# A split first weight unit, fewer loads ahead of it, and three pieces of small work in other places

**Profiler page.** The page is one execution under the profiler, slowest core; times in us unless marked ns, Lnnn a source line. Parts: engine busy times, 40 slices in busy tenths (PEclk is TensorE's granted clock), DMA queues, the critical chain, the costliest instruction groups (busy, mean ns, idle before and its releaser), DMA issues.

```text
span 2273.5 us, 42779 instructions
## 1 busy us (share of the span) xinstructions
PE 2182.4 (96%) x17102; PEld 2078.6 (91%) x17102; DVE 1563.0 (69%) x2161; ACT 1131.0 (50%) x1453; POOL 250.8 (11%) x342
## 2 busy tenths in 40 slices
PE   7999998999999999999999999999999999999998
PEld 7999998799999999999989998888889978888996
DVE  5876546665557776665487654698677759968775
ACT  4654444554355554544456443545565544455552
POOL 0012101022100000121040221000002300000220
PEclk8999998999999999999999999999999999999999
DMA  6457643266554444475544675444376544536662
GB/s 194 136 144 200 192 153 112 68 162 190 192 178 151 149 149 153 130 201 190 179 143 131 172 205 205 119 143 149 142 192 185 200 152 131 156 141 185 185 203 111
DMA packets 432655, 367.89 MB, mean 162 GB/s; under 512 B 20733, under 2 KB 404353, under 8 KB 432521
## 3 DMA queue, kind: packets, MB, share of 16 engines
q1 hardware_dynamic: 430744, 364.56, 52.3%
q0 software_dynamic: 1264, 0.71, 0.1%
q10 hardware_dynamic: 512, 0.72, 0.1%
HBM read 364.89 MB, written 1.05 MB: 161 GB/s over the span
## 4 chain that ended last, share of the span: by engine, by line
PE 74%; DVE 16%; ACT 5%; issue 3%; DMA 1%; SPq 0%; ACTq 0%; DVEq 0%
PE bank L532 68%; DVE weights_lo L2135 5%; DVE Z L2734 2%; ACT weights_hi L1592 2%; PE bank L563 1%; DVE rots L2324 1%; PE bank L1093 1%; PE bank L1125 1%; PE bank L1106 1%; DVE rots L2327 1%; DVE Q L2325 1%; DVE Q L2329 1%; PE bank L843 0%; DVE hT L2815 0%; DVE rots L2812 0%
## 5 line engine op out<-in xcount | busy, mean ns | idle before, releaser
L2135 DVE TENSOR_TENSOR weights_lo<-weights,weights_hi 128x2048 fp32r<-128x2048 f32 x343 | 809.7, 2363 | 415.2 <-ACT weights_hi L1592 413.1
L532 PE MATMUL bank<-h_hi,weights_hi 128*128 128x256 f32 x3520 | 1006.1, 286 | 23.5 <-DVE weights_lo L2135 11.5
L532 PE MATMUL bank<-h_lo,weights_hi 128*128 128x256 f32 x3520 | 990.4, 281 | 0.0
L532 PE MATMUL bank<-h_hi,weights_lo 128*128 128x256 f32 x3520 | 989.7, 281 | 0.0
L1592 ACT CAST weights_hi<-weights 128x2048 fp32r<-128x2048 f32 x343 | 654.2, 1909 | 488.3 <-PE bank L532 475.4
L532 PEld LDWEIGHTS bank<-h_hi,weights_hi 128*128 128x128 f32 x3520 | 670.0, 190 | 39.4 <-issue 20.5
L532 PEld LDWEIGHTS bank<-h_lo,weights_hi 128*128 128x128 f32 x3520 | 670.2, 190 | 2.0 <-issue 1.9
L532 PEld LDWEIGHTS bank<-h_hi,weights_lo 128*128 128x128 f32 x3520 | 669.6, 190 | 0.0
L532 PE MATMUL bank<-hid_hi,weights_hi 128*128 (+1 forms) x528 | 147.4, 279 | 0.0
L532 PE MATMUL bank<-hid_lo,weights_hi 128*128 (+1 forms) x528 | 147.4, 279 | 0.0
L532 PE MATMUL bank<-hid_hi,weights_lo 128*128 (+1 forms) x528 | 147.4, 279 | 0.0
(11 more groups left out here) (363 smaller groups left out, 2919.1 us busy)
## 6 DMA issues: line engine op xcount, KB each, us to landing
weights<-in_f_w_gu SPq DMA_DIRECT2D x176, 512.0 KB, 5.0
weights<-in_f_w_out SPq DMA_DIRECT2D x88, 512.0 KB, 4.2
weights<-in_w_up SPq DMA_DIRECT2D x88, 512.0 KB, 5.0
weights<-in_w_in SPq DMA_DIRECT2D x82, 512.0 KB, 4.6
weights<-in_c_w_qkv SPq DMA_DIRECT2D x72, 512.0 KB, 4.5
weights<-in_a_w_qkv SPq DMA_DIRECT2D x48, 512.0 KB, 4.6
weights<-in_w_down SPq DMA_DIRECT2D x44, 512.0 KB, 4.0
weights<-in_a_w_o SPq DMA_DIRECT2D x16, 512.0 KB, 4.2
```

The costliest lines, as they stand in the source:

```text
L532: mm = nc.tensor.matmul(out, x, y, start=(first and n == 0), stop=(last and n == 2), skip_group_check=True)
L2135: v_.tensor_tensor(w_lo[slot][:], raw[slot][:], w_hi[slot][:].bitcast(F32), ALU.subtract).then_inc(lo_ready, 1)
```

**Timings so far.**

| what | value |
|---|---|
| median of three runs | 2271.95 us (2270.88 to 2272.84) |
| span of the profiled execution | 2273.5 us |
| PE busy | 2182.4 us, 96% |
| DVE busy | 1563.0 us, 69% |
| ACT busy | 1131.0 us, 50% |
| granted TensorE clock, whole span | 0.980 |
| granted clock, 14.00 to 26.40 us | 0.80 |
| granted clock, 26.40 to 43.00 us | 0.74 |
| granted clock, 1136.00 to 1160.00 us | 0.86 |
| chain that ended last | PE 74%, DVE 16%, ACT 5%, issue 3%, DMA 1% |

**Task.**

```python
def rms_norm(x, g):
    return x * lax.rsqrt(jnp.mean(x * x, axis=-1, keepdims=True) + EPS) * g
...
for i in range(DEPTH):                       # DEPTH = 4
    h = rms_norm(x, attn_norm[i])
    x = x + mixer(h)                         # A, B, C, A
    x = x + swiglu(rms_norm(x, ffn_norm[i]), f_w_gu[i], f_w_out[i])
h = layer_norm(rms_norm(x, final_norm), ln_in_g, ln_in_b)
for l in range(DEPTH_2):                     # DEPTH_2 = 2
    h = layer_norm(ALPHA * h + token_mix(h, positions, ...), ln1_g[l], ln1_b[l])
    h = layer_norm(ALPHA * h + conv_ffn(h, ...), ln2_g[l], ln2_b[l])
...
def conformer_conv(u, dw_w, dw_b, ln_g, ln_b, w_pw):     # inside token_mix
    a, gate = jnp.split(u, 2, axis=-1)
    h = causal_dwconv(a * jax.nn.sigmoid(gate), dw_w, dw_b)
    return jax.nn.silu(layer_norm(h, ln_g, ln_b)) @ w_pw
...
def rope(x, positions):                      # inside token_mix: ang from the positions
    ang = positions[..., None] * inv_freq
    cos, sin = jnp.cos(ang), jnp.sin(ang)
```

**Change tried.** The first unit is loaded, rounded and split in two halves, with semaphores of their own. The rows that only the second stack needs are no longer among the first loads (`N_FIRST`), the rows are transposed ahead of x, ScalarE copies one of four pairs of x, and the transposes are framed by products without a reader (`WARM`). The loads of the second and third unit no longer wait for the rows, and the tables and other constants go out behind them. For the norms ahead of the first two mixers VectorE adds the eight tiles of squares to two, so that TensorE sums two instead of eight. `second` is called in the down projection of the third layer, behind the refill of the first unit, and uses another area. The four steps of the convolution norm and its split stand two half-units later.

```diff
+ADDED_BY_DVE = ((0, "attn_norm", 0), (1, "attn_norm", KT))
+ANGLES_IN = 2
+WARM = 8, 10
...
-M_CLN_AT = {24: 0, 26: 1, 28: 2, 30: 3}
-M_CLN_SPLIT = 32
+M_CLN_AT = {26: 0, 28: 1, 30: 2, 32: 3}
+M_CLN_SPLIT = 34
...
-        ang, turns, scr, red = (K[:, 1024 + T * i:1024 + T * (i + 1)] for i in range(4))
+        ang, turns, scr, red = (V[:, 4096 + T * i:4096 + T * (i + 1)] for i in range(4))
...
 PE, next_unit:
-                pe.wait_ge(lo_ready, u.index + 1)
+                if u.index:
+                    pe.wait_ge(lo_ready, u.index + 1)
+                else:
+                    pe.wait_ge(half_lo, 1)
...
 PE, tiles:
+                    if halved and j == k // 2:
+                        pe.wait_ge(lo_ready, 1)
...
 PE, start:
                 pe.wait_ge(ident_ready, 3)
+                for n in range(WARM[0]):
+                    nc.tensor.matmul(banks[7][:, 0:P], ident[:], ones[:], start=True, stop=True)
+                pe.wait_ge(rows_landed, 16 * len(row_loads(0)))
+                r = open_item(4)
+                close(nc.tensor.transpose(banks[4][:, 0:N_FIRST], prow1[0:N_FIRST, :], ident[0:N_FIRST, 0:N_FIRST]), r)
                 pe.wait_ge(x_landed, 16)
...
-                pe.wait_ge(rows_landed, 16 * len(row_loads(0)))
-                r = open_item(4)
-                close(nc.tensor.transpose(banks[4][:, 0:P], prow1, ident[:]), r)
...
-                for b in (5, 6):
-                    x = open_item(b)
-                    close(nc.tensor.matmul(banks[b][:, 0:P], ident[:], ident[:], start=True, stop=True), x)
-                    items["idle", b] = x
+                for n in range(WARM[1]):
+                    nc.tensor.matmul(banks[7][:, 0:P], ident[:], ones[:], start=True, stop=True)
...
 PE, norm_sums:
-                    if norm[0] in items["summed"]:
-                        pe.wait_ge(squares_added, count(squares_added, 2))
-                        tiles_left = range(2)
-                    else:
-                        pe.wait_ge(squares_ready, count(squares_ready, 4))
-                        tiles_left = range(KT)
+                    pe.wait_ge(squares_added, count(squares_added, 2))
                     s = open_item(7)
-                    close(stats(7, 0, sq, tiles_left), s)
+                    close(stats(7, 0, sq, range(2)), s)
...
 SP:
-                if n == 1:
-                    sp.wait_ge(rows_landed, 16 * len(row_loads(0)))
-                    for dst, name in ((tab, "c_tab"), (rotm, "c_rotm"), (invf, "c_invf")):
-                        sp.dma_start(dst[:], t[name]).then_inc(consts_landed, 16)
+                if n == SLOTS:
+                    for dst, src in ((tab, t["c_tab"]), (rotm, t["c_rotm"][:, 2, :]), (invf, t["c_invf"])):
+                        sp.dma_start(dst[:], src).then_inc(consts_landed, 16)
...
-                    load(u, u.loads)
+                    if u.index:
+                        load(u, u.loads)
+                    else:
+                        w = rows_of("a_w_qkv", 0)
+                        for a, b, landing in ((0, 4, half_landed), (4, 6, landed[0]), (6, 8, landed[0])):
+                            sp.dma_start(view(256)(raw[0])[:, a:b, :], w[:, a:b, 0:256]).then_inc(landing, 16)
...
 ACT, refills (and the same on DVE):
                 for u in head:
                     refill(u)
+                    if behind_first and u is head[0]:
+                        behind_first()
...
 ACT, ahead of the phases:
-            round_unit(0, 1)
+            x = items["start"][0][1]
+            done(x)
+            free(nc.scalar.copy(xT[:, 2:4, :], banks[x.bank][:].rearrange("p (m n) -> p m n", m=2)), x)
+            round_first(0)
...
 ACT, rms:
+                    if j == 1 and not late:
+                        round_first(1)
+                if not late:
+                    round_unit(1, 1)
                 for j in range(4):
                     s = slice(2 * j, 2 * j + 2)
                     fn(ordered(sq[:, s, :], False), ordered(xT[:, s, :], True), ACT.Square).then_inc(squares_ready, 1)
                 if late:
                     refill(late.pop())
                 else:
-                    round_unit(1, 1)
                     round_unit(2, 1)
...
 ACT and DVE, ffn:
-                refills((tag, "down"), True)
+                refills((tag, "down"), True, second if tag[1] == ANGLES_IN else None)
...
 DVE:
+            def add_squares():
+
+                n = count(squares_added, 2) - 1
+                dve.wait_ge(squares_ready, count(squares_ready, 4))
+                v_.tensor_tensor(sq[:, 0:4, :], sq[:, 0:4, :], sq[:, 4:8, :], ALU.add).then_inc(squares_added, 1)
+                dve.wait_ge(squares_added, n)
+                v_.tensor_tensor(sq[:, 0:2, :], sq[:, 0:2, :], sq[:, 2:4, :], ALU.add).then_inc(squares_added, 1)
...
 DVE, rms:
+                    if j == 2 and not late:
+                        rest_first(1)
+                first = not late
+                if first:
+                    rest(1, 2)
+                if tag in ADDED_BY_DVE:
+                    add_squares()
...
```

More of the change, by code:

```diff
@@ L130, in row_starts @@
     for name, rows in ROWS:
+        if name == "ln_in_g_2":
+            first, n = n, P
         at[name] = n
@@ L135, in row_starts @@
         n += len(B_ROWS)
-    return at, n
-ROW, N_ROWS = row_starts()
+    return at, first, n
+ROW, N_FIRST, N_ROWS = row_starts()
 ROW_TILES = -(-N_ROWS // P)
@@ L189, in build @@
         tab = sb("tab", [P, 6, T])
-        rotm = sb("rotm", [P, 3, P])
+        rotm = sb("rotm", [P, P])
         ident = sb("ident", [P, P])
@@ L307, in build @@
         landed = [sem(f"weights_landed{s}") for s in range(SLOTS)]
+        half_landed = sem("half_landed")
+        half_hi = sem("half_hi")
+        half_lo = sem("half_lo")
         hi_ready = sem("hi_ready")
@@ L534, in product, with tiles @@
                 return mm
-            def tiles(outs, w, cols, src, k=KT, gate=None):
+            def tiles(outs, w, cols, src, k=KT, gate=None, halved=False):
                 for j in range(k):
+                    if halved and j == k // 2:
+                        pe.wait_ge(lo_ready, 1)
                     if gate is not None:
@@ L610, in _ @@
             norm = [None]
-            items["summed"] = []
             def norm_sums():
                 if norm[0]:
-                    if norm[0] in items["summed"]:
-                        pe.wait_ge(squares_added, count(squares_added, 2))
-                        tiles_left = range(2)
-                    else:
-                        pe.wait_ge(squares_ready, count(squares_ready, 4))
-                        tiles_left = range(KT)
+                    pe.wait_ge(squares_added, count(squares_added, 2))
                     s = open_item(7)
-                    close(stats(7, 0, sq, tiles_left), s)
+                    close(stats(7, 0, sq, range(2)), s)
                     items[norm[0]] = [s]
@@ L655, in _, with rotation @@
             token_items = []
-            def rotation(r, x, m, n=2 * T, lo=0, hi=P, i=None):
+            def rotation(r, x, n=2 * T, lo=0, hi=P, i=None):
                 pe.wait_ge(bank_free[x.bank], x.free if i is None else i * x.step_free + x.free)
-                close(nc.tensor.matmul(banks[r.bank][lo:hi, 0:n], rotm[lo:hi, m, lo:hi],
+                close(nc.tensor.matmul(banks[r.bank][lo:hi, 0:n], rotm[lo:hi, lo:hi],
                                        pre[x.pre][lo:hi, 0:n], start=True, stop=True), r)
@@ L901, in attn_a @@
                     if n == 0:
-                        close(tiles(halves(x.bank), w, (0, P), h, gate=gate), x, u)
+                        close(tiles(halves(x.bank), w, (0, P), h, gate=gate, halved=i == 0), x, u)
                     for half in range(2):
@@ L1296, in between @@
                         r = open_item(2 + k % 2)
-                        rotation(r, it[M_TURNED[k]], 2, n=2 * T if k else T)
+                        rotation(r, it[M_TURNED[k]], n=2 * T if k else T)
                         rr.append(r)
@@ L1386, in _ @@
                     norm[0] = arg
-                    if arg[1] == "ffn_norm" or arg[0] % 3 != 1 and arg[0]:
-                        items["summed"].append(arg)
-                        count(squares_ready, 4)
+                    count(squares_ready, 4)
                 elif kind == "A":
@@ L1437, in _ @@
                             sp.dma_start(lamv[:, 2 * v + l, :], t[name][l:l + 1, :].to_broadcast([P, HD])).then_inc(lam_landed, 16)
-                if n == 2:
                     for (a, b, col) in ((0, P, Z_V), (P, P + 8, Z_WI)):
@@ L1520, in _ @@
                     added[1] += KT
-                    if arg in items["summed"]:
+                    if arg in ADDED_BY_DVE:
+                        added[2] += 2
+                    else:
                         add_squares()
@@ L1592, in round_unit, with round_first @@
                 nc.scalar.copy(w_hi[slot][:], raw[slot][:]).then_inc(hi_ready, 1)
```

(42 more changed lines are left out.)

**Effect.** Faster: a run takes 1.2% less time than it did.

The changed kernel takes 2244.9 us (median of four runs, 2242.02 to 2247.84) against 2272.39 us for the kernel before (2270.88 to 2275.44): 27.5 us less, a ratio of 0.9877 with a 95% interval from 0.9865 to 0.9889. The profiled execution has a span of 2245.6 us, against 2273.5 us; it is the slowest of the four. PE is busy for 2171.9 us (97%), DVE for 1565.2 us (70%), ACT for 1130.6 us (50%), and the granted clock over the span is 0.988 where it was 0.980.

The account below looks back on a forecast made before the run. The prediction took TensorE, busy for 96% of the span, to set the time. Its terms, 10 + 3.5 + 4.5 + 5 = 23 us saved, gave about 2249 us, with a range from 2239 to 2260 us.

Parts of the forecast that it names:

- Start: Kernel start: second weight unit near 20.5 us instead of 26.36 us, sums from 32 records to 8; counted as 10 us.
- the first product would hardly move: Kernel start: the very first product hardly moves, since the x transposes now stand behind the rows.
- Second mixer: Second mixer's sums cut from 3.86 us to about 1 us, VectorE's two additions hidden under weight rounding; counted as 3.5 us.
- Angles: Ahead of the last mixer: ScalarE's 8.06 us and TensorE's 4.4 us waits covered in a down projection; counted as 4.5 us.
- Convolution norm: Moving the sums gives back only VectorE's own holes, some 2.5 us in each of two mixers; counted as 5 us.
- The strongest way to the other side: Start gains nothing from shared DMA engines, angles starve TensorE of weights for 8 us: about 2278 us; slower had chance 0.03.

**Why the forecast came out right.**

The forecast was 2249 us, from 2239 to 2260 us, and faster with a chance of 0.92. The kernel takes 2244.9 us, 27.5 us less than before where 23 us less were forecast. **The main cause is that four pieces of small work no longer hold up TensorE or VectorE, and their gains add up.** Each was put alone into the kernel before: the loads of the second and third unit directly behind the first gave 6.5 us, the additions of squares on VectorE 6.5 us, the angles in the down projection 6.6 us, the convolution norm two half-units later 8.7 us. That is 28.3 us by sum (26.6 us by the four ratios to the kernel before), and all four together gave 28.5 us in one kernel, at the same ratio to the kernel before (0.9877) as the whole change.

The total owes something to luck, since the terms missed both ways. One was counted some 2 us too high (the second mixer), the others too low (the convolution norm by some 4 us, the start by 1 to 3 us, the angles by 1 to 2 us). Point by point:

- *Start, counted as 10 us: right in kind, too small.* The forecast had the second weight unit near 20.5 us instead of 26.36 us, and it begins at 19.87 us. It left open how much of the slow clock would go. With all of the change the first mixer's scores begin 12.6 us earlier; with the four pieces together 11.3 us, with the loads alone 7.4 us, with the additions alone 5.6 us (of which 1.4 us lie ahead of the sums and are not theirs). The gains of the loads and of the additions both contain clock: with the loads sent at once there is no gap between the first two units, and the granted clock from 21 to 27 us is 1.00; with 8 records of sums instead of 32 the 24 products behind them take 2.94 us at a clock of 1.00 instead of 4.46 us at 0.62. Without the products that nothing reads the clock from 14 to 21 us is 0.76, and 1.00 with them. The Trainium skill (TensorE: Matmul & The Clock Gate, "Part 1: The HAM clock gate") says that the throttled state is the default and that activity releases it; these two values agree.
- *That the first product would hardly move: right.* It went from 13.90 us to 13.56 us. The transposes of x now stand behind the rows and begin at 8.01 us instead of 6.67 us, and the first unit is rounded in halves. The 3.09 us of products without a reader behind the transposes do not hold it back: without them it starts at 14.38 us.
- *Second mixer, counted as 3.5 us: too large.* The step said that VectorE's two additions hide under the rounding of the weights. They do not: TensorE now waits 1.7 us for them there, in all four kernels that have them. 3.86 us of sums became 1.7 us of wait and 1.05 us of sums, which leaves 1.1 us. That the changed kernel gains 3.8 us between the first and the second mixer's scores is for the rest a difference between single profiles: in the four kernels with long sums that stretch takes 333.3 to 336.5 us, in the four with short ones 331.3 to 334.8 us, and the two means differ by 1.4 us. The clock behind the sums, of which the step hoped for a little, shows no clear gain.
- *Angles, counted as 4.5 us: right, a little small.* Alone they gave 6.6 us in the times, and 5.4 us between the third and the fourth mixer's first scores in their own trace, as in that of the changed kernel. TensorE lost the wait of 4.4 us and, behind it, 2.3 us of clock (24 products in 2.94 us instead of 5.25 us). ScalarE now waits 6.10 us for the angles in the down projection, and TensorE waits for nothing there, so the rounded units ahead cover it, as forecast.
- *Convolution norm, counted as 5 us: the mechanism was right, the size too small.* The step said that moving the sums gives back only the holes that VectorE itself has, some 2.5 us in each of two mixers. Moved alone, the norm gave 8.7 us in the times and 4.3 us in the first of the two mixers in the trace. The forecast's size fits VectorE's three short waits of 1.2, 0.8 and 0.8 us, up to the first scores of the mixer. It left out that VectorE waits for the later scores too: its waits for score products fell from 8.6 to 5.6 us over the mixer, 2.2 us more than the first of them, while 0.7 us came back in its waits for rounded weights. That TensorE's own loss, 4.4 us of wait and 2.3 us of slow clock in the first mixer, would not come back in full was right.
- *The strongest way to the other side, that the loads would crowd each other and the angles starve TensorE,* did not happen: the DMA moved 292 GB/s from 14 to 21 us, and the third unit's remainder was ready in time.

Some of what the two profiles differ by is not the change. Ahead of the moved norm, the first mixer "m" gains 1.4 us in the changed kernel, in one of VectorE's waits for rounded weights (0.9 us instead of 2.3 us). The kernel with the angles alone has 0.9 us there as well, the kernel with the norm alone 2.3 us. The clock goes with it: in the 11 us from the layer norm's transposes on it is 0.84 where the wait is 0.9 us, and 0.63 where it is 2.3 us. In the last two feed-forward parts the changed kernel's profile loses some 2 us each. In the last it is a lower clock at the start (1.3 us) and a slower pace of the products at full clock (1.1 us), and the part before it has both signs as well (a clock of 0.69 instead of 0.85 in its first 11 us, 767 products in 90 us instead of 773). The slower pace appears in one such part with the angles alone, too, and the clock of 0.69 with the norm alone. What sets either from one execution to the next stays open.

**What to carry to other kernels.**

Where one engine is busy for 96% of the span, look for the few places in which it stands behind small work of another engine, and price each twice: the wait itself, and the products behind it that run at the lower clock. Where the engine that releases the wait is itself busy almost without a break, take as the gain what that engine idles, its waits for all others included and counted to the end of the stage, and not what the first engine waits: here 4.3 us in a mixer, where TensorE lost 6.7 us. Work that is handed to another engine hides only if that engine is done in time: the same two additions cost TensorE no wait at the first mixer and 1.7 us at the second. Here the parts added up (28.3 us one by one, 28.5 us together), so each could be put alone into the kernel before, and the sum told whether the rest of the change did anything.

**What the runs showed of the hardware.**

The clock behind a sparse stretch differs between kernels that do the same work there: the 48 products behind the second mixer's long sums took 6.99, 7.13, 7.26 and 8.44 us in four kernels that differ only elsewhere, and behind the short sums 5.76, 7.26, 7.29 and 7.35 us in four others. The Trainium skill (TensorE: Matmul & The Clock Gate, "Part 1: The HAM clock gate") says that the number of slow products at the start of a kernel varies between runs of the same kernel; these values show a variation of the same kind in the middle of a span, but between kernels.

Dense products at a granted clock of 1.00 ran at two paces: 773 or 774 in 90 us in most profiles of the last two feed-forward parts, 766 or 767 in four of them, in three different kernels.

Idle products held the clock at 1.00 where it was 0.76 without them, and yet no more than 1.1 us of it was left at the first scores: in the changed kernel's chain of waits, the work from 9.74 to 29.74 us is VectorE's and ScalarE's alone.
